# Layer 1 in ten groups instead of nine, and a fixed order of work beside the last attention tile

## The diff under test

Layer 1 before: groups of 2 (sample and one), 4, 4, 4, 3, 4, 4, 4, 4 tiles. After: 4 (sample and three), 4, 3, 3, 3, 4, 4, 3, 3, 2. Both lists break at the end of the first stream. The norms of group 1, which stood beside the last attention tile, now stand in the steps of group 0. The pieces beside the last attention tile are listed by hand, one list for each of its 16 score chunks; in that list PREP and the first CW stand behind FINb and its gate instead of ahead of it. For every other tile G3b (the second gate) stands ahead of G1c (the gelu product). The closing part is written for any group length.

```diff
--- before.py
+++ after.py
@@ -83,8 +83,8 @@
 
 
 def make_groups():
-    groups, t = [[SAMPLE, position(0)]], 1
-    for size in (4, 4, 4, 3, 4, 4, 4, 4):
+    groups, t = [[SAMPLE, position(0), position(1), position(2)]], 3
+    for size in (4, 3, 3, 3, 4, 4, 3, 3, 2):
         groups.append([position(k) for k in range(t, t + size)])
         t += size
     return groups
@@ -117,7 +117,7 @@
 def segments(g):
 
     if g == 0:
-        return [(2, 0, 0, NSAMPLE), (0, 0, NSAMPLE, 128)]
+        return [(2, 0, 0, NSAMPLE), (0, 0, NSAMPLE, 384)]
     t = prompt_tile(GROUPS[g][0])
     return [(t // NTILE, t % NTILE * 128, 0, tokens_of(g))]
 
@@ -193,7 +193,7 @@
         if n + 2 < NT:
             beside.append(("A0b", n + 2, 0))
         if n + 1 < NT:
-            beside.extend([("G1c", n + 1, 0), ("G3b", n + 1, 0), ("G2d", n + 1, 0)])
+            beside.extend([("G3b", n + 1, 0), ("G1c", n + 1, 0), ("G2d", n + 1, 0)])
         if n > 0:
             beside.append(("O", n - 1, 1))
         if n + 1 < NT:
@@ -203,11 +203,9 @@
         if n == SAMPLE + 2:
             beside.append(("STATE", 0, 0))
         if n == NT - 1:
-            beside = [("PREP", 0, 0), ("N1L", 0, 0), ("N1L", 0, 1), ("POST", n - 1, 3), ("FIN", n - 1, 0), ("CW", 0, 0), ("FINb", n - 1, 0), ("OT", n - 1, 0), ("G4", n, 0), ("G4b", n, 0)]
-            beside.extend([("N1", 0, 0), ("N1L", 1, 0), ("O", n - 1, 0), ("N1", 0, 1), ("N1L", 1, 1), ("NB", 0, 0), ("W1B", 0, 0), ("CW", 0, 1), ("O", n - 1, 1), ("N1", 1, 0), ("N1L", 1, 2), ("NB", 0, 1)])
-            beside.extend([("CW", 0, 2), ("N1", 1, 1), ("N1L", 1, 3), ("NB", 1, 0), ("CW", 0, 3), ("N1", 1, 2), ("NB", 1, 1), ("CW", 0, 4), ("N1", 1, 3), ("NB", 1, 2)])
-            beside.extend([("CW", 0, 5), ("CW", 0, 6), ("CW", 0, 7), ("NB", 1, 3)])
-        slots = spread(beside, n)
+            slots = last_slots()
+        else:
+            slots = spread(beside, n)
         nq = len(chunks(n))
         for h in range(4):
             for q in range(nq):
@@ -224,7 +222,7 @@
     last = NT - 1
     out.extend([("POST", last, 3), ("FIN", last, 0)])
 
-    closing = {0: [("ONES", 0, 0)], 1: [("FINb", last, 0)], 3: [("OT", last, 0)], 4: [("O", last, 0), ("O", last, 1)], 6: [("PASS2", 0, 0)]}
+    closing = {0: [("ONES", 0, 0)], 1: [("FINb", last, 0)], 3: [("OT", last, 0)], 4: [("O", last, 0), ("O", last, 1)], 9: [("PASS2", 0, 0)]}
     closing.update((s, [("WO1", k, s)]) for k, s in enumerate((8, 10, 11, 12)))
     late = {
         4: [("P2R", 0), ("P2A", 0), ("P2A", 1), ("P2C", 0)],
@@ -273,7 +271,7 @@
         if 0 < c < 7:
             tail(tails)
         out.append(("PG", g, c))
-        if 0 < g < NG - 1:
+        if g < NG - 1:
             if 4 <= c < 4 + len(tiles_of(g + 1)):
                 out.append(("NB", g + 1, c - 4))
             if 2 <= c < 2 + len(tiles_of(g + 1)):
@@ -295,30 +293,46 @@
 
 
     e, p = NG - 1, NG - 2
-    out.extend([("P2C", p, 7), ("P2B", p, 6), ("CV", e, 5), ("ST", e, 4), ("P2B", p, 7), ("CV", e, 6), ("ST", e, 5), ("XT", p, 1), ("XT", p, 2), ("CV", e, 7), ("ST", e, 6)])
+    loads = [("XT", p, i) for i in range(1, len(tiles_of(p)))]
+    out.extend([("P2C", p, 7), ("P2B", p, 6), ("CV", e, 5), ("ST", e, 4), ("P2B", p, 7), ("CV", e, 6), ("ST", e, 5), *loads[:2], ("CV", e, 7), ("ST", e, 6)])
     tails = [("TL", p, (i, j)) for i in range(len(tiles_of(p))) for j in range(2)]
     tail(tails)
-    out.extend([("ST", e, 7), ("P2S", e, 0), ("XT", p, 3)])
+    out.extend([("ST", e, 7), ("P2S", e, 0), *loads[2:]])
     tail(tails)
     out.append(("P2R", e, 0))
     tail(tails)
     chain = []
     for x in range(10):
         chain.extend([(k, e, x - back) for k, back in (("P2A", 0), ("P2C", 1), ("P2B", 2)) if 0 <= x - back < 8])
+    loads = [("XT", e, i) for i in range(len(tiles_of(e)))]
     for m, piece in enumerate(chain):
         out.append(piece)
         if m % 3 == 2:
             tail(tails)
         if m in (8, 14):
-            out.append(("XT", e, (m - 8) // 6))
+            out.append(loads.pop(0))
     while tails:
         tail(tails)
-    out.extend([("XT", e, 2), scaled_later.pop(0), ("XT", e, 3)])
+    out.extend(loads[:1])
+    out.append(scaled_later.pop(0))
+    out.extend(loads[1:])
     tails = [("TL", e, (i, j)) for i in range(len(tiles_of(e))) for j in range(2)]
     while tails:
         tail(tails)
     out.extend(scaled_later)
     return out
+
+
+def last_slots():
+
+    n = NT - 1
+    quarters = [
+        [("POST", n - 1, 3)], [("FIN", n - 1, 0)], [("FINb", n - 1, 0), ("PREP", 0, 0)], [("N1L", 0, 0), ("N1L", 0, 1)],
+        [("OT", n - 1, 0), ("G4", n, 0), ("G4b", n, 0)], [("N1", 0, 0), ("N1L", 0, 2), ("CW", 0, 0)], [("O", n - 1, 0)], [("N1", 0, 1), ("N1L", 0, 3), ("NB", 0, 0)],
+        [("CW", 0, 1), ("W1B", 0, 0)], [("O", n - 1, 1)], [("N1", 0, 2), ("NB", 0, 1), ("CW", 0, 2)], [("N1", 0, 3), ("CW", 0, 3)],
+        [("NB", 0, 2), ("CW", 0, 4)], [("NB", 0, 3), ("CW", 0, 5)], [("CW", 0, 6)], [("CW", 0, 7)],
+    ]
+    return quarters
 
 
 def spread(beside, n):
```

## The program it belongs to

```python
# layer 0 (even): attention and gating MLP behind one projection
y = x + einsum('bte,ed->btd', concatenate([out_a, out_b], axis=-1), w_out)
...
# layer 1 (odd): Conformer convolution
def _conv_layer(x, conv_state, norm_g, w_in, w_dw, b_dw, ln_g, ln_b, w_out):
    xn = _rmsnorm(x, norm_g)
    z = jnp.einsum('btd,de->bte', xn, w_in)
    a, b, g = jnp.split(z, [C_WIDTH, 2 * C_WIDTH], axis=-1)
    u = a * jax.nn.sigmoid(b)
    ...
    c = lax.conv_general_dilated(ctx, w_dw[:, None, :], window_strides=(1,), padding='VALID', ...,
                                 feature_group_count=C_WIDTH) + b_dw
    c = jax.nn.silu(_layernorm(c, ln_g, ln_b)) * jax.nn.silu(g)
    y = x + jnp.einsum('btc,cd->btd', c, w_out)
    return y, ctx[:, -(CONV_WIDTH - 1):]
# then a final rmsnorm
```

## Where the time went without the edit

| | before |
|---|---|
| time, median of 3 runs | 1689.55 us (1688.24 to 1854.18) |
| profiled execution, its own time | 1688.02 us |
| its span on the slowest core | 1686.5 us (cores 1677.3 to 1686.5) |
| PE (TensorE matmul) busy | 1507.4 us, 89% |
| DVE (VectorE) busy | 883.1 us, 52% |
| ACT (ScalarE) busy | 903.2 us, 54% |
| POOL (GpSimd) busy | 564.5 us, 33% |
| mean granted TensorE clock, by core | 0.964 to 0.972 |

### Its profile

The page is one execution under the profiler, slowest core; times in us unless marked ns, Lnnn a source line. Parts: engine busy times, 40 slices in busy tenths (PEclk is TensorE's granted clock), DMA queues, the critical chain, the costliest instruction groups (busy, mean ns, idle before and its releaser), DMA issues.

```text
span 1686.5 us, 39664 instructions; the slowest of 8 cores (1677.3 to 1686.5 us)
## 1 busy us (share of the span) xinstructions
PE 1507.4 (89%) x13518; PEld 897.5 (53%) x13518; DVE 883.1 (52%) x1768; ACT 903.2 (54%) x1856; POOL 564.5 (33%) x812
## 2 busy tenths in 40 slices
PE   4588999999998999999997677999999999999984
PEld 3255666676776566666775453444445444444431
DVE  2266567565546666656453410436456463637366
ACT  2244566767775556676776522444445353544452
POOL 2465555544444555544444510100101110010012
PEclk9799999999999999999999778999999999999998
DMA  9864144332111222111112426645654655454434
GB/s 191 124 116 79 52 86 113 77 95 58 58 58 39 76 77 77 52 64 58 58 39 67 100 47 127 150 128 135 167 141 127 175 144 149 127 165 123 134 106 150
DMA packets 113894, 173.07 MB, mean 103 GB/s; under 512 B 33985, under 2 KB 74961, under 8 KB 113698
## 3 DMA queue, kind: packets, MB, share of 16 engines
q1 hardware_dynamic: 90962, 131.21, 26.6%
q0 software_dynamic: 22736, 39.33, 12.3%
HBM read 132.57 MB, written 60.00 MB: 114 GB/s over the span
## 4 chain that ended last, share of the span: by engine, by line
PE 62%; DVE 9%; issue 8%; DMA 7%; ACT 5%; POOL 4%; SPq 3%; DVEq 0%; another core or an unknown queue 0%; ACTq 0%; POOLq 0%
PE pA L690 6%; PE pB L690 6%; PE pS L837 6%; PE pO L799 5%; PE pA L825 5%; PE pB L825 5%; PE pS L825 4%; PE pS L778 3%; PE pM L860 3%; PE pA L707 3%; PE pT L860 3%; PE pB L707 3%; DMA w<-w_in 3%; SPq L1466 2%; PE pB L811 2%
## 5 line engine op out<-in xcount | busy, mean ns | idle before, releaser
L943 ACT ACTIVATE PT<-pS 128x512 bf16<-128x512 f32 (+2 forms) x390 | 214.5, 575 | 75.1 <-PE pS L778 74.4
L690 PE MATMUL pB<-w,xnT 128*128 128x512 bf16 x640 | 154.5, 385 | 8.4 <-DMA w<-w_in 8.4
L690 PE MATMUL pA<-w,xnT 128*128 128x512 bf16 x640 | 152.9, 382 | 5.6 <-DMA w<-w_in 5.6
L837 PE MATMUL pS<-U,cw 128*32 128x512 bf16 (+3 forms) x2560 | 130.3, 346 | 28.9 <-DMA U<-u_scr 15.4
L799 PE MATMUL pO<-VA,PT 128*128 128x130 bf16 x2176 | 146.0, 221 | 5.9 <-DVE T L1138 3.6
L799 PEld LDWEIGHTS pO<-VA,PT 128*128 128x128 bf16 x2176 | 135.0, 99 | 9.6 <-issue 6.4
L778 PE MATMUL pS<-qT,KT 128*128 128x256 bf16 x726 | 131.8, 275 | 7.7 <-ACT PT L943 7.7
L943 ACT ACTIVATE PT<-pM 128x512 bf16<-128x512 f32 (+1 forms) x194 | 111.8, 576 | 49.0 <-PE pM L778 48.7
L1179 DVE SCALAR_TENSOR_TENSOR u<-tb,pB 128x512 bf16<-128x512 f32 (+2 forms) x72 | 45.3, 629 | 137.4 <-PE pB L825 112.7
L837 PEld LDWEIGHTS pS<-U,cw 128*32 128x32 bf16 x2560 | 57.3, 98 | 89.9 <-issue 50.1
L825 PE MATMUL pA<-XN,w1a 128*128 128x512 bf16 (+2 forms) x432 | 97.4, 371 | 8.3 <-ACT tb L969 5.4
(11 more groups left out here) (203 smaller groups left out, 3175.1 us busy)
## 6 DMA issues: line engine op xcount, KB each, us to landing
U<-u_scr SPq DMA_DIRECT2D x224, 135.0 KB, 3.0
x_scr<-xg SPq DMA_DIRECT2D x33, 512.0 KB, 2.8
x1n<-x_scr SPq DMA_DIRECT2D x33, 512.0 KB, 4.6
xg<-x SPq DMA_DIRECT2D x32, 512.0 KB, 4.3
xt<-x_scr POOLq DMA_DIRECT2D x32, 512.0 KB, 6.0
y<-xt SPq DMA_DIRECT2D x32, 512.0 KB, 2.7
ko<-T SPq DMA_DIRECT2D x32, 256.0 KB, 2.2
vo<-T SPq DMA_DIRECT2D x32, 256.0 KB, 2.8
```

What stands on the lines that cost most here:

```text
L690: mm = pe.matmul(bank[b][:, :], input_of(piece[1])[:, dt, :], w0[:, j, dt, :], start=dt == 0, stop=dt == 7)
L837: mm = pe.matmul(bank[b][32 * q : 32 * q + 32, c0 : c0 + w], cw[:, x, q, r, :], U4[:, s % 3, q, first + 4 * r : first + 4 * r + w], start= ...
L943: act.activation(out=PT[:, p % NPT, k, 0:e], in_=bank[b][:, 0:e], func=AF.Exp, scale=0.125).then_inc(out[b], 1)
```

## Timing with the edit

New time over old: 0.9838, so faster.

The changed kernel takes 1662.61 us (median of 4 runs) against 1689.37 us: the ratio is 0.9838, 95% interval 0.9816 to 0.9861, so 27 us or 1.6% faster. The experiments ran later on two other chips, runs 1 to 4 on chip A, where the kernel before took 1685.5 us, and runs 5 to 8 on chip B, where it took 1685.9 us and the changed kernel 0.9834 (0.9811 to 0.9856) of that. Every ratio in this text leaves out the executions in the chip's slower state, in which the cores of one die show a lower clock and a longer time.

What follows compares the result with a forecast made beforehand. It took TensorE to be held by waits at the seam of the layers and nearly full in layer 1. Gains and losses of 9 + 4 + 5 + 5 - 5 + 5 - 5 = 18 us gave 1671 us, range 1655 to 1686.

Steps and rivals of the forecast that it cites:

- within 2%: Whole kernel: the changed time stays within 2% of the time before, chance 0.84.
- The weights' pieces delay the attention gate, 9 us: Last attention tile: GpSimd gates before sending for taps and building weights, taking 9 us off TensorE's 11.3 us wait.
- Four norm tiles in place of six, 4 us: Last attention tile: only four norm tiles stand there, taking 4 us off the 9.2 us wait for transposed norm tiles.
- The longer first group hides the scratch round trip, 5 us: Layer 1's first group: 400 columns, not 144, cover more of u's memory round trip, 5 us off 15.4 us.
- the strongest way to the other side: Layer 1's first group: sync queue holds eight steps 3 us longer each, short end gives nothing back; time 1700 us.
- The clock gives back 5 us: Seam of the layers: the clock, lowered beside the waits, recovers and gives 5 us back over the whole stretch.
- One more group and three more of three tiles cost 5 us: Layer 1: one more group and three more groups of three tiles are charged 5 us.
- the short end gives 5 us and loses 5 us: Kernel's end: 256 columns halve the 11.2 us wait for normalised tiles, gaining 5 us; narrow last steps lose 5 us.

Runs made afterwards that it cites:

- runs 1 to 4: Kernel before with weights' pieces late, 0.9994; changed kernel with weights early, 0.987, with old gate order, 0.9884, with only its ten groups, 0.9945.
- runs 5 to 8: Changed kernel unedited, 0.9834, with attention-output chain together, 0.9889, with second stream in four groups of four, 0.9786; kernel before with only gate order changed, 0.9986.

## Review

### Why the prediction was right in direction and too small

The changed kernel took 1662.6 us against 1689.4 us, a ratio of 0.984. The prediction said 1671 us, 1655 to 1686 us, within 2% as the likeliest: right in direction and class, but 18 us of gain were forecast and 27 us came. The main cause of the gain lies beside the last attention tile: from the gate product of tile 31 to the first matmul of layer 1 the kernel took 61.9 us before and 43.3 us after, 18.6 of the 27 us, while TensorE's work stayed the same (1507.4 and 1509.0 us busy). What went there is its waiting: for the attention gate 0.6 us in place of 11.3 us, for norm tiles 3.7 us in place of 9.2 us. With the ten groups alone, without the fixed places and the gate order, that stretch took 53.9 us, so the two norm tiles fewer are worth 8 us; the fixed places took it on to 42.9 us, 11 us more. The other large gain, in the first stream's part of layer 1, was lost again in the second stream's.

Point by point:

- *The weights' pieces delay the attention gate, 9 us.* Mis-sized, and in part the wrong mechanism. The wait did fall from 11.3 to 0.6 us. But with only those pieces moved back in the old kernel, 5.9 us of it stayed on a core that had 10.1 us, the stretch was 3.1 us shorter and the time did not move (0.9994, 0.9962 to 1.0026). The other half of the wait is the chain of square, power, gain and gate itself, which the old rule set beside one score chunk. Setting it together again in the changed kernel brought back 4.7 us of wait and 2.7 us of the stretch; setting the weights early again brought back 3.8 us of wait and some 4 us of the stretch. I had read the wait's last releaser and taken 9 of its 11.3 us for that cause. These two shares, 7 us (9 us core by core), leave 2 to 4 us of the 11 us of the fixed places without a run of their own: the places of the norm tiles and the higher clock are both in it.
- *Four norm tiles in place of six, 4 us.* Right in kind, half in size: 8 us in the stretch with the groups alone, read against a kernel before on another chip.
- *The longer first group hides the scratch round trip, 5 us.* The wait fell by 14.7 us, from 15.4 to 0.7 us, but new waits of 9.0 us (for the squares of the convolution's tile, `ysq`) and 8.0 us (for u) stood in the same place (7.2 and 0.7 us before). The first steps of layer 1 in the changed kernel, in the chain that ended last on core 0: start, duration, step.

```profile
951.63 1.72 DMA u_scr<-u
...
957.49 0.34 SPq L1463
...
957.94 0.37 SPq L1468
...
958.35 4.94 DMA u_scr<-u
...
963.36 0.32 SPq L1480
...
967.60 0.38 SPq L1463
```

  In each of the steps from the second on the sync queue sends a norm load (L1463), stores u (L1468), waits for that store (4.9 us here, 4.7 us in the next step) and then issues eight loads (L1480, 963.36 to 967.5 us): 10.1 us a step, where TensorE has 4.1 us of projections. The Trainium skill (DMA: Bandwidth & Descriptors, Anatomy of one DMA — SWDGE (gpsimd) path) says that a semaphore wait for a DMA is done by the sequencer that issues it, ahead of the dispatch; the trace agrees: the eight loads stand behind the store's landing, and the next norm load behind them. But it is not for the stored tile that TensorE stands. The longest wait under each of the two new names, 8.0 and 6.9 us, ends behind a norm load (`x1n`; the changed kernel, core 0, around 975 us and around 1039 us):

```profile
973.00 1.06 ACT L974 ACTIVATE xs<-x1n 128x1024 bf16<-128x1024 f32 x1 [7.98 <-DMA x1n<-x_scr]
...
975.36 0.75 DVE L1172 TENSOR_SCALAR xs<-x1n,stt 128x1024 bf16<-128x1024 f32 x1 [7.99 <-POOL stt L1373]
...
976.11 0.56 DVE L1193 SCALAR_TENSOR_TENSOR u<-tb,pB 128x400 bf16<-128x400 f32 x1
976.82 3.40 PE L825 MATMUL pB<-wo,oT 128*128 128x512 bf16 x8 [8.03 <-DVE u L1193]
```

```profile
1038.21 1.06 ACT L974 ACTIVATE xs<-x1n 128x1024 bf16<-128x1024 f32 x1 [12.00 <-DMA x1n<-x_scr]
...
1040.48 3.60 PE L851 MATMUL pS<-U,cw 128*32 128x512 bf16 x32 [6.92 <-ACT ysq L998]
```

  The norm load of 967.60 us went out behind the eight loads. ScalarE, which takes its pieces in order, stood 7.98 us for it, VectorE stood for the norm behind ScalarE, and TensorE for the u behind the norm. So the cost is that of the next group's norms, which the change moved from the last attention tile into these steps: the same wait of TensorE for u, 5.0 to 8.3 us long, stands in every kernel with the new first group, on each of four cores looked at. The prediction had named this queue, with its norm loads, as the strongest way to the other side, 3 us in each of eight steps; it came as single waits. What the term of 5 us is worth by itself no run shows. The first stream's part of layer 1 as a whole, with the shorter scratch waits, the higher clock, these new waits and three groups of three tiles, took 10.2 us less (324.9 against 335.1 us).
- *The clock gives back 5 us.* The clock rose as forecast: 0.74 to 1.00 from 920 to 940 us, and 0.80 to 0.94 over the first group of layer 1. Its share was not measured by itself.
- *One more group and three more of three tiles cost 5 us; the short end gives 5 us and loses 5 us.* The signs were right and the sum of -5 us too small, because the cost of the narrow steps was mis-sized. With the second stream in four groups of four, all else as changed, layer 1 took 695.0 us in place of 707.9 us: 13 us for this part alone. The end is 18.7 us shorter with the short group and the way to it 33.4 us longer; of the difference, 7.2 us are matmul time and 7.5 us idle time. I had expected the wait of 11.2 us at the end to halve; it is 10.7 us. Why it did not shorten with half the columns no run tested.
- *Left out: the gate order.* The prediction had no term for it. It ran through all 33 tiles: the wait for the gate's tensor fell from 23.1 to 12.6 us, and layer 0 reached the second-last tile 4.7 us earlier (about 8 us earlier between two kernels on one chip, 907.3 and 899.0 us, that up to there differ in this alone).

Summed by stage, the gate order gave 4.7 us ahead of the last attention tiles where the sum had nothing, the stretch beside the last tile gave 18.6 us and the first stream's part of layer 1 10.2 us where it had 9, 4 and 5 us and 5 us of clock less the narrow groups, and the second stream's part took 7.6 us more. Errors of both signs cancel in the total, so that it fell inside the range is in part luck.

The ten groups as a whole pay, 0.9945 (0.9929 to 0.9961), by what they do at the seam and in the first stream; their last part works against it.

### What to carry to other kernels

A wait's last releaser is not its length: undo that one cause on paper and see what the wait would end at next, here a chain over three engines that held TensorE for 5.9 of 10.1 us. Spread such a chain over several pieces of TensorE's work, one link beside each. Work that is moved out of a crowded place brings its loads with it: ask behind what they will queue, and which engine will stand for them. And a short last group is bought with narrow steps for its whole length: it pays only if its end saves more than those steps lose, and here it saved 18.7 us and lost 33.4 us.

### What the runs showed that I had not expected

A store of the same size (two stores of a 400-column tile, through the same queue, core 0 of the changed kernel) took 1.7 us with nothing issued ahead of it. In the next four steps, with the eight scratch loads and one norm load of 512 KB ahead of it, it took 4.9, 4.7, 4.5 and 5.7 us. In the three steps behind those, with the eight loads ahead of it and no norm load, it still took 3.9, 4.4 and 3.0 us. So the norm load accounts for part of the longer store at most. In the kernel before, where the tile has 144 columns and no norm load stands in these steps, the store took 1.6 to 1.8 us right behind eight loads. The eight loads took 3.6 to 4.7 us to issue in either kernel. The Trainium skill (Trainium Kernel Development and Optimization, Key Constraints) says that DMAs from several engines share the same 16 DMA engines, so that issuing from several of them saves only the issue time; no run here moved the loads to another queue, but 3.6 to 4.7 us of a step of 9.4 to 10.2 us are such issue time.
